# Fewer expert slices and w_out kept as bf16 in scratch, their conversion spread over the gate stage, and a reordered output projection

### Which function is being tuned?

```python
h = rms_norm(x, g_mix)
proj = h @ w_in            # q/k/v of both branches, gate_a, gate_b
y_a = swa_attention(qa, ka, va, sinks) @ w_up_swa
y_b = moba_attention(qb, kb, vb) @ w_up_moba
merged = sigmoid(gate_a) * y_a + sigmoid(gate_b) * y_b
x = x + merged @ w_out                     # 2048 x 2048
h = rms_norm(x, g_ffn)
x = x + hierarchical_moe(h, ...)           # 16 experts, 512 wide
```

### What does the change do?

It takes 108 instead of 122 expert slices into the scratch tensor, chosen evenly over the slices, and adds the 8 column groups of w_out (1 MB each in bf16, counted as two units). The attention steps issue 5 and 10 units where they issued 4 and 11; what is left is issued in the gate stage, two units behind each load, where it was issued all at once behind the first two loads. w_out is loaded from scratch by SyncE. The second pass of the output projection begins with the two column groups that are still in the slots, so that 14 loads are issued where there were 16. The second half of x is loaded tile by tile in the first pass, and the first seven expert slices are issued between the two passes, where they were issued behind the second.

```diff
-    conv = [i for i in range(192) if i >= 9 and i % 3 != 0]
+    NCONV = 108
+    conv = [i for i in range(9, 192) if (i - 9) * NCONV // 183 != (i - 8) * NCONV // 183]
     wbf_d = nc.dram_tensor("wbf", [len(conv), 128, 2048], BF16).ap()
+    wobf_d = nc.dram_tensor("wobf", [8, 128, 4096], BF16).ap()
...
+    conv_todo = [("e", j) for j in range(36)]
+    for i in range(8):
+        conv_todo += [("o", i)] + [("e", 36 + i * 4 + x) for x in range(4)]
+    conv_todo += [("e", j) for j in range(68, len(conv))]
     def convert(n):
...
+        while n > 0 and conv_todo:
+            kind, j = conv_todo.pop(0)
+            if kind == "e":
+                n -= 1
+                prog.add("pool", lambda e, j=j: e.dma_start(out=wbf_d[j], in_=wexp_d[conv[j]]),
+                         writes=[B_conv[j]], dsem=S_conv[conv_group[j]])
+            else:
+                n -= 2
+                prog.add("pool", lambda e, j=j: e.dma_start(out=wobf_d[j], in_=wo_d[j]),
+                         writes=[B_convo[j]], dsem=S_convo[j // 4])
...
-                convert(4)      # sliding-window steps
+                convert(5)
...
-                convert(11)     # block-sparse steps
+                convert(10)
...
+    def load_x1_tile(t):
+        prog.add("sp", lambda e: e.dma_start(out=x1[:, t, :], in_=xs_own[:, t, :]),
+                 writes=[B_x1[t]] + ([B_hTo] if t == 4 else []), dsem=S_x1[t - 3])
     def early_loads():
         load_gate(0)
         load_gate(1)
         load_x1(0)
-        convert(len(conv))
...
         if c >= 2:              # gate stage, column block c
             load_gate(c)
+            convert(2)
...
-    load_x1(1)                  # behind the gate stage
+    convert(len(conv))
...
+    def load_wo():
+        i = wl[0]
+        wl[0] += 1
+        if i < 14:
+            s = i % NWO
+            prog.add("sp", lambda e: e.dma_start(out=woslot[s].rearrange("p a b -> p (a b)"), in_=wobf_d[i % 8]),
+                     reads=[B_convo[3 if i % 8 < 4 else 7]], writes=[B_wo[s]], dsem=S_wo[s])
...
-            prog.add("pool", lambda e: e.dma_start(out=woslot[s].rearrange("p a b -> p (a b)"), in_=wo_d[i % 8]),
-                     writes=[B_wo[s]], dsem=S_wo[s])
...
     for pas in range(2):
-        for cg in range(8):
-            s = (pas * 8 + cg) % NWO
+        for ci in range(8):
+            cg = ci if pas == 0 else (ci + 6) % 8
+            s = ci % NWO
...
-            load_wo()
-    for i in range(7):
-        load_slice(i)
+            if pas == 1 or ci < 6:
+                load_wo()
+            if pas == 0 and ci < 4:
+                load_x1_tile(4 + ci)
+        if pas == 0:
+            prog.add("pool", lambda e: e.tensor_copy(out=flag_m[0:1, 0:1], in_=x1[0:1, 7, 0:1]),
+                     reads=[B_x1[7]], writes=[B_flag])
+            for i in range(7):
+                load_slice(i)
```

More of the change, by code:

```diff
@@ L474, in build_program @@
     conv_last = {g: max(j for j in range(len(conv)) if conv_group[j] == g) for g in range(NCG)}
-    nconv = [0]
-    def convert(n):
[L478 to L484, removed]
+    S_convo = [new_sem() for _ in range(2)]
+    B_convo = [Buf("convo%d" % i) for i in range(8)]
+    conv_todo = [("e", j) for j in range(36)]
+    for i in range(8):
+        conv_todo += [("o", i)] + [("e", 36 + i * 4 + x) for x in range(4)]
+    conv_todo += [("e", j) for j in range(68, len(conv))]
+    def convert(n):
+        while n > 0 and conv_todo:
[8 more added lines that the diff above has]
+                         writes=[B_convo[j]], dsem=S_convo[j // 4])
     def load_wcols(c0):
@@ L984, in build_program @@
     B_x1 = [Buf("x1_%d" % t) for t in range(8)]
-    S_x1 = [new_sem() for _ in range(2)]
+    S_x1 = [new_sem() for _ in range(5)]
     xs_own = xs[NOWN:NKV, :].rearrange("(t p) d -> p t d", p=128)
@@ L996, in load_x1 @@
     def load_x1(half):
-        Bh = B_hTp if half == 0 else B_hTo
-        prog.add("sp", lambda e: [e.dma_start(out=x1[:, t, :], in_=xs_own[:, t, :]) for t in range(half * 4, half * 4 + 4)],
-                 writes=B_x1[half * 4:half * 4 + 4] + [Bh], dsem=S_x1[half], ndma=4)
+        prog.add("sp", lambda e: [e.dma_start(out=x1[:, t, :], in_=xs_own[:, t, :]) for t in range(4)],
+                 writes=B_x1[0:4] + [B_hTp], dsem=S_x1[0], ndma=4)
+    def load_x1_tile(t):
+        prog.add("sp", lambda e: e.dma_start(out=x1[:, t, :], in_=xs_own[:, t, :]),
+                 writes=[B_x1[t]] + ([B_hTo] if t == 4 else []), dsem=S_x1[t - 3])
     def early_loads():
@@ L1179, in build_program @@
     barrier(all_attn_bufs, [B_wr] + B_LT + [B_L, B_comb, B_M, B_pos, B_ones, B_wsp, B_flag, B_rts] + B_ss2l + B_sg + B_wsl)
+    wl = [0]
+    def load_wo():
[6 more added lines that the diff above has]
+    load_wo()
+    load_wo()
     prog.add("sp", lambda e: e.dma_start(out=gbc2, in_=gffn_bc[:, :]), writes=[B_gbc2], dsem=S_gbc2)
```

### Where does the old version spend its time?

How to read it: one execution, slowest core, us unless ns; L and a number is a source line. 1 busy time by engine, 2 the same in 40 slices (tenths; PEclk the granted TensorE clock), 3 DMA queues, 4 the chain that set the end, 5 groups by cost and what they waited for, 6 DMA issues and landing times.

```text
span 2036.7 us, 30772 instructions; the slowest of 8 cores (2021.2 to 2036.7 us)
## 1 busy us (share of the span) xinstructions
PE 1660.8 (82%) x11220; PEld 1074.7 (53%) x11342; DVE 821.3 (40%) x1244; ACT 744.8 (37%) x1246; POOL 146.4 (7%) x290
## 2 busy tenths in 40 slices
PE   1576677889998998884299999789858989899996
PEld 1442244565666666442144444478736666666662
DVE  2723433544434443411021222124343676566765
ACT  3734444556666666660011111003322232322321
POOL 0010100200201200020000000000000000000000
PEclk9998788899999999887599999999979999999997
DMA  8574591599897999589834345655617969699695
GB/s 219 191 93 59 86 115 21 72 117 106 105 117 101 111 122 120 116 117 111 114 63 89 67 82 96 167 108 110 107 23 185 244 156 242 169 223 231 171 247 193
DMA packets 57436, 264.14 MB, mean 130 GB/s; under 512 B 10592, under 2 KB 10848, under 8 KB 49440
## 3 DMA queue, kind: packets, MB, share of 16 engines
q0 software_dynamic: 27520, 160.45, 56.1%
q1 hardware_dynamic: 29760, 101.62, 14.9%
HBM read 414.08 MB, written 72.35 MB: 239 GB/s over the span
## 4 chain that ended last, share of the span: by engine, by line
PE 68%; DVE 10%; ACT 7%; issue 5%; DMA 5%; another core or an unknown queue 3%; SPq 0%; DVEq 0%; ACTq 0%; POOLq 0%
PE psum L1077 11%; PE psum L1483 11%; PE psum L573 10%; PE psum L594 6%; PE psum L1082 5%; PE psum L1519 5%; PE psum L1264 4%; PE psum L918 4%; PE psum L900 3%; PE psum L1505 3%; DMA arena<-xs 2%; DMA arena<-wo 2%; PE psum L1418 2%; DVE arena L1427 2%
## 5 line engine op out<-in xcount | busy, mean ns | idle before, releaser
L573 PE MATMUL psum<-arena 128*128 128x512 bf16 (+1 forms) x1031 | 277.5, 401 | 26.4 <-DVE arena L546 21.5
L1077 PE MATMUL psum<-arena 128*128 128x512 bf16 x1001 | 226.6, 381 | 65.4 <-DMA arena<-wup 64.0
L1483 PE MATMUL psum<-arena 128*128 128x256 bf16 x2048 | 244.2, 273 | 0.0
L1483 PEld LDWEIGHTS psum<-arena 128*128 128x128 bf16 x2048 | 200.8, 98 | 49.5 <-issue 0.8
L911 ACT ACTIVATE arena<-psum 128x512 bf16<-128x512 f32 x352 | 197.4, 593 | 31.8 <-PE psum L900 31.3
L918 PE MATMUL psum<-arena 128*128 128x256 bf16 x832 | 164.3, 280 | 48.6 <-ACT arena L908 41.9
L1077 PEld LDWEIGHTS psum<-arena 128*128 128x128 bf16 x1024 | 100.6, 98 | 186.5 <-issue 67.3
L573 PEld LDWEIGHTS psum<-arena 128*128 128x128 bf16 x1072 | 106.4, 102 | 128.4 <-issue 56.3
L900 PE MATMUL psum<-arena 78*128 78x256 bf16 x832 | 164.9, 280 | 0.0
L546 DVE SCALAR_TENSOR_TENSOR arena<-psum,arena 64x512 bf16<-64x512 f32 (+3 forms) x121 | 89.5, 739 | 171.4 <-ACT arena L543 164.2
L1508 DVE TENSOR_TENSOR arena<-psum,arena 128x1024 f32<-128x1024 f32 x128 | 154.0, 1222 | 6.9 <-PE psum L1505 0.8
(11 more groups left out here) (151 smaller groups left out, 1824.0 us busy)
## 6 DMA issues: line engine op xcount, KB each, us to landing
wbf<-wexp POOLq DMA_DIRECT2D x122, 512.0 KB, 54.9
arena<-wbf SPq DMA_DIRECT2D x122, 512.0 KB, 8.2
arena<-wexp POOLq DMA_DIRECT2D x70, 512.0 KB, 9.4
arena<-win POOLq DMA_DIRECT2D x58, 512.0 KB, 7.4
arena<-xs SPq DMA_DIRECT2D x24, 1024.0 KB, 6.8
arena<-wo POOLq DMA_DIRECT2D x16, 1024.0 KB, 8.1
arena<-wup POOLq DMA_DIRECT2D x16, 512.0 KB, 9.3
y<-arena SPq DMA_DIRECT2D x4, 2048.0 KB, 7.0
```

Source lines behind the costliest of these rows:

```text
L573: prog.add("pe", lambda e, k=k: e.matmul(PS(bank, 0, n), lhsT=wslot[s][:, k, :], rhs=src[:, k, lo:lo + n], start=(k == 0), stop=(k == 15)) ...
L1077: prog.add("pe", lambda e, k=k, bank=bank, wt=wt, tl=tl: e.matmul(PS(bank), lhsT=wt[:, k, :], rhs=hTo[:, k, tl:tl + 512], start=(k == 0), ...
L1483: prog.add("pe", lambda e, k=k, f=f, bank=bank, Wv=Wv: e.matmul(PS(bank, f * 256, f * 256 + 256), lhsT=Wv[:, k, :], rhs=X[:, k, e4 * 256:( ...
```

### How long did it take before?

| | before |
|---|---|
| median of 3 runs | 2044.9 us (2044.54 to 2047.3) |
| profiled execution, its own time | 2038.24 us |
| its span, slowest core | 2036.7 us |
| TensorE (PE) busy | 1660.8 us, 82% |
| VectorE (DVE) busy | 821.3 us, 40% |
| ScalarE (ACT) busy | 744.8 us, 37% |
| GpSimd queue (software_dynamic) | 160.45 MB, 56.1% of 16 engines' span |
| SyncE queue (hardware_dynamic) | 101.62 MB, 14.9% |
| HBM read, written | 414.08 MB, 72.35 MB |

### What was predicted before the run?

The prediction took TensorE in the gate stage to be bound by one 64.0 us wait for weights queued behind conversions. Sum: 2044.9 - 64 - 14 + 6 - 2 = about 1971 us, range 1956 to 1990 us.

### Faster or slower?

Faster: a run takes 3.7% less time than it did.

The kernel after takes 1970.09 us (median of 4 runs, 1968.69 to 1972.33) against 2045.11 us (median of 4 runs) on the same chip. The ratio is 0.9632, with a 95% interval of 0.9616 to 0.9649: 75.0 us less.

The account below looks back on a forecast made before the run.

Parts of the forecast that it names:

- 2 us less of matmuls at half the clock: Whole kernel: shorter TensorE waits also save about 2 us of matmuls run at half clock.
- The wait vanishes whole, -64 us: Gate stage, third column block: TensorE's 64.0 us wait for gate and up-projection weights behind 21 conversions goes entirely, -64 us.
- Room for two conversions in a column block: Gate stage: loads of about 8.7 us plus two units of 9 us take 17.7 of a block's 20.7 us.
- The forecast's way to end slower: Gate loads land some 16 us late each second block, experts pay all 25 us: about 2103 us; slower given 0.03.
- w_out from scratch, -14 us: Output projection: bf16 w_out on the other queue takes about 3.1 us per 1 MB under 7 us of matmuls, -14 us.
- the first expert slices come earlier but nothing waits for them: Output projection: issuing the first expert slices earlier was given no cost in us.
- 14 more float32 slices, +6 us out of 25 us of transfers: Experts: 14 more float32 slices add 25 us of transfers, engine share about 0.82 to 0.87; most hides, +6 us allowed.
- No term for the rest of the kernel: Outside gate stage, output projection and experts: the sum holds no separate term, apart from about 2 us of half-clock matmuls.

### Why was the prediction right?

The forecast was 1971 us, added up from 64 us less of one long wait in the gate stage, 14 us less of waits for w_out, 2 us less of matmuls at half the clock, and 6 us more in the experts; the kernel takes 1970.09 us. The main cause is the order of transfers on one queue. Before, TensorE stood still for 64.0 us at the third column block of the gate stage (62.8 to 66.8 us by core), because the block's weights stood behind 21 conversions on the GpSimd queue. With those 21 conversions alone issued two behind each load, and the rest of the kernel as before, the gate stage fell from 400.6 to 333.6 us, exactly what the whole change reaches, and the kernel to 0.9672 of its time; the whole change has 0.9632. With the conversions put back ahead in the kernel after, a wait of 81.5 to 86.3 us returned and the one execution taken needed 2052.32 us.

1. **The wait vanishes whole, -64 us: right.** The gate stage lost 67.0 us in the median of the cores, and the wait was 64.8 us in their median. The other 2.2 us are the matmuls behind the wait: on the slowest core 31 of them took 9.15 us against 7.07 undisturbed, the first 8 at a granted clock of 0.50 (1.2 GHz) and 446 ns each, against 226 ns. The forecast had put 2 us of such matmuls for the whole kernel. The Trainium skill, in "DMA: Bandwidth & Descriptors", section "Two DMAs through the same engine are not ordered", says that within one queue of an engine descriptors start in order. The trace agrees: the gate weights that were issued behind the conversions landed 73.4 us (gates) and 77.0 us (up-projection) after their issue in the median in the kernel before, and 8.3 and 13.3 us in the kernel after.

2. **Room for two conversions in a column block, beside its loads 17.7 of 20.7 us of the DMA engines: right, and the margin is narrow.** The forecast's way to end slower, gate loads that land late because they share the engines, did not come: no core waited for gate weights. The trace of the kernel after has the engines busy 0.81 of the time from 1050 to 1150 us, 16.8 us of a block. Such waits come with one conversion more. With three behind each load (and 122 slices converted) the share was 1.03, TensorE waited ten times for 20 us in all, the gate stage grew by 27.4 us, and the kernel took 0.9774 of the time of before. The price of 4.5 us a conversion, read as 0.524 MB at 117 GB/s, holds there too: 27 conversions and 27 loads in 200 us make 22.2 us for a block, of which 8.7 are loads.

3. **w_out from scratch, -14 us: the direction right, the size wrong.** The stretch from the first matmul of the output projection to the first of the experts lost 10.5 us (235.1 to 224.6). The step that failed is the one that the first expert slices come earlier but nothing waits for them. Nothing waits for the slices, but w_out waits beside them: seven float32 slices, released when the last x tile lands, run beside the last w_out load of the first pass, which then takes 13.2 us instead of about 6, and TensorE waits 4.3 to 6.4 us on every core. Behind a wait of 5.8 us the next 112 matmuls took 14.3 us where 12.4 is the undisturbed pace (the granted clock was 0.50 for the first 3.8 us), so the loss was some 7 us. With the seven slices held back behind the second pass the waits were at most 0.9 us on every core and the stretch 217.5 us, 17.6 us less than before, more than the forecast. The Trainium skill, in the same page, section "Issuing engines are not separate DMA queues", says that transfers issued by different engines run on the same 16 DMA engines and interleave. The 13.2 us beside the slices and 6.1 us without them agree. That the bf16 form of w_out removed the waits of before is argued, not shown. The longest of them, 8.7 of 14.5 us, was for a load issued at 1307.4 us that landed some 15 us later, where the median of such loads is 8.4 us; from 1300 to 1322 us the SyncE queue, which had the four x tiles of the second half at once, moved 3.79 MB beside it, 52.1% of the engines' time. The change also spaces these tiles out, and no run has one without the other.

4. **14 more float32 slices, +6 us out of 25 us of transfers: the direction right, most of it hidden as forecast, the size about half.** The experts' stretch took 3.0 us more than before (461.7 against 458.7 us), and with 122 slices converted, three behind each load, in the otherwise new kernel it took 456.9 us, 4.8 us less than with 108. The engines' share went from 82.0% to 86.2%, as forecast 0.82 to 0.87. The waits for slices rose from 0 to 3.0 us by core to 2.8 to 10.1; not all of that reaches the end.

5. **No term for the rest of the kernel: right.** The time until the gate stage changed by 0.4 us, although the attention steps now issue other numbers of conversions, and the tail by 0.7 us.

So the whole came out within 1 us of the forecast partly by luck, because errors cancelled: the gate stage gave 67.0 us where the wait and the half-clock matmuls were put at 66, the experts lost 3 us less than allowed and the rest of the kernel 1.1 us less than before, against 3.5 us less gained in the output projection. The expert term is the one that the runs settle least closely: the kernels with 122 converted slices took 456.4 to 458.7 us for that stage, those with 108 took 460.0 to 461.8, so the price of the 14 slices is known only to lie between 1.3 and 5.4 us.

### What carries over to other kernels?

When bulk transfers share a queue with loads that the next step needs, put them behind each load in portions that fit, and size the portion by the queue's own price: here two units at 4.5 us and 8.7 us of loads fit into 20.7 us, and three did not. Fewer conversions can be worth their price: 14 more float32 loads cost the experts 1 to 5 us, while converting those 14 too, with three units behind each load, cost the gate stage 27 us. And what is loaded early without need is not free: seven slices, issued 188 us before the experts began, cost the stage that they ran in 7 us.

### What did the runs show of the hardware that was not expected?

A wait of 2 or 3 us can cost TensorE's clock nearly as much as one of 64 us, or nothing at all. Behind the single wait of 64.0 us in the kernel before, 31 matmuls took 9.15 us (3.57 and 5.36 with 0.22 of idle time) against 7.07 undisturbed, and the granted clock of the first 3.55 us was 0.50. With three conversions behind each load, TensorE waited ten times in the gate stage of the slowest core. Behind the waits of 3.12, 2.45, 2.83, 2.66 and 2.01 us the next 31 or 32 matmuls took 8.65, 8.75, 8.39, 8.69 and 8.75 us, 1.3 to 1.7 us too much each; the first 3.1 us behind the first of them had a granted clock of 0.50. Behind the waits of 0.47, 0.50, 1.44, 1.98 and 2.64 us they took 7.07. So the length of a wait alone did not decide: 2.01 us cost 1.7 us more and 2.64 us nothing. On that core the waits and the slower matmuls add up to 28.0 us; in the median of the cores the stage was 27.4 us longer than with two conversions, and the granted clock in two windows of 100 us of it was 0.97 to 0.98 where it was 1.00 without waits. What decides between the two outcomes stays open.
